# Expert jobs that fetch raw residual rows and finish their tokens in slot order, without a scatter

## The diff under test

The split rows for the gather are now those of h itself, without norm and gain. A job's gather also fetches, by two narrow matmuls with Sel, each slot's norm factor and its token number (slot_info). ACT copies the raw rows to rowB; DVE multiplies them by factor and gain into the rows that are turned (scaled_row). ACT keeps a copy of the raw rows (rowA). A job's results are not scattered: DVE adds them to rowA (z_chunk), ACT squares them (z_square) and takes the root, DVE scales by the final norm and gain (z_out), and GpSimd sends the 128 rows to their places in the output by an indirect transfer, whose indices for unused slots lie out of bounds. For the first three jobs this is done between the first panels of the next job, for the last one at the end. The last job is written out apart and gathers nothing for a next one. The tensors osq, gF, orow and moe_o share memory with parts that are free by then.

```diff
-        yh = moe_r[:, 2 * KT * P:2 * KT * P + 2 * D].rearrange("p (o c) -> p o c", o=2)
+        moe_o = nc.alloc_sbuf_tensor_at("moe_o", [P, 2 * D], F32, offset=arena_at + 4 * 2 * KT * P)
+        orow, gF = moe_o[:, 0:D], moe_o[:, D:2 * D]
+        rowA, rowB = h[:, 0, :], h[:, 1, :]
+        osq = [tmp[:, 1, 2 * DE:2 * DE + BANK], tmp[:, 1, 2 * DE + BANK:2 * DE + 2 * BANK], wk[:, BANK:2 * BANK], wk[:, 2 * BANK:3 * BANK]]
+        INFO, INFOS = 96, 100
...
             with sp.If(extra > GROUPS):
                 job(MOE + GROUPS * JOB, over * PER)
+                sp.wait_ge(out_done, 16 * GROUPS + 16)
             sp.end_ifs()
-            for half in range(2):
-                at = half * (D // 2)
-                for t, done in enumerate((fin_t0, fin_t1)):
-                    sp.wait_ge(done, 2 * half + 2)
-                    sp.dma_start(out[0, t * P:(t + 1) * P, at:at + D // 2], tmp[:, t, at:at + D // 2]).then_inc(out_done, 16)
-
-            sp.wait_ge(out_done, 64)
+            sp.wait_ge(out_done, 16 * GROUPS)
...
-            pool.memset(SelT.bitcast(F32), 0.0).then_inc(tri_ready, 1)
-
-            pool.wait_ge(gain_in, 96)
-            for t in range(TOK):
-                for c in range(NC):
-                    pool.wait_ge(add_done, 16 + t * NC + c + 1)
-                    pool.tensor_tensor(tmp[:, t, c * BANK:(c + 1) * BANK], h[:, t, c * BANK:(c + 1) * BANK],
-                                       gB[:, c * BANK:(c + 1) * BANK], ALU.mult).then_inc(xn_ready, 1)
-            pool.wait_ge(xn_ready, 8)
-            pool.dma_start(gB[:, :], norm_final_g_2.rearrange("(a d) -> a d", a=1).to_broadcast([P, D])).then_inc(gain_in, 16)
-
-            pool.wait_ge(gain_in, 112)
-            for c in range(NC):
-                pool.wait_ge(fin_added, 2 * c + 2)
-                pool.tensor_tensor(tmp[:, 1, c * BANK:(c + 1) * BANK], h[:, 1, c * BANK:(c + 1) * BANK],
-                                   gB[:, c * BANK:(c + 1) * BANK], ALU.mult).then_inc(fin_gained, 1)
+            pool.iota(sti[:, 3:3 + TOK], pattern=[[-P, TOK]], base=2 * T, channel_multiplier=-1).then_inc(tri_ready, 1)
+
+            pool.wait_ge(ssq_ready, 22 + TOK * NC)
+            pool.dma_start(gF, norm_final_g_2.rearrange("(a d) -> a d", a=1).to_broadcast([P, D])).then_inc(final_in, 16)
+
+            def send(jb):
+
+                pool.wait_ge(idx_ready, jb + 1)
+                pool.wait_ge(o_done, jb * NC + NC)
+                pool.indirect_dma_start(out[0, :, :], bass.IndirectOffsetOnAxis(ap=sti[:, 5:6], axis=0), orow, None,
+                                        bounds_check=T - 1, oob_is_err=False).then_inc(out_done, 16)
+
+            for jb in range(GROUPS):
+                send(jb)
+            pool.wait_ge(jobs_ready, 1)
+            extra = nc.gpsimd.value_load(sti[0:1, 0:1], min_val=GROUPS, max_val=GROUPS + 1)
+            with pool.If(extra > GROUPS):
+                send(GROUPS)
+            pool.end_ifs()
...
-                    a.wait_ge(xn_ready, t * NC + q + 1)
-                    a.wait_ge(rscale_ready, t + 1)
-                    fn(tH[:, t, q * BANK:(q + 1) * BANK], tmp[:, t, q * BANK:(q + 1) * BANK], ACT.Copy,
-                       scale=st[:, RS + t:RS + t + 1]).then_inc(thi_ready, 1)
-
-            def gathered(count, q, bank=0):
+                    a.wait_ge(add_done, 16 + t * NC + q + 1)
+                    fn(tH[:, t, q * BANK:(q + 1) * BANK], h[:, t, q * BANK:(q + 1) * BANK], ACT.Copy).then_inc(thi_ready, 1)
+
+            def raw_row(count, q, bank=0):
 
                 a.wait_ge(gath_done, count + (q + 1))
-                fn(tok_rows[:, q * BANK:(q + 1) * BANK].rearrange("s (k p) -> s k p", p=P),
-                   ps[:, bank, :].rearrange("s (p k) -> s k p", p=P), ACT.Copy).then_inc(rows_ready, 1)
+                fn(rowB[:, q * BANK:(q + 1) * BANK], ps[:, bank, :], ACT.Copy).then_inc(raw_rows, 1)
+
+            def rows_home(jb):
+
+                a.wait_ge(raw_rows, jb * 4 + 4)
+                fn(rowA, rowB, ACT.Copy).then_inc(row_home, 1)
+
+            def z_square(count, c):
+
+                a.wait_ge(z_done, count + c + 1)
+                fn(osq[c], orow[:, c * BANK:(c + 1) * BANK], ACT.Square,
+                   accum_out=st[:, SSQ + c:SSQ + c + 1]).then_inc(z_sq, 1)
+
+            def z_root(count):
+                a.wait_ge(z_sum, count)
+                root(st[:, SS:SS + 1], st[:, RT:RT + 1], 1.0 / D, st[:, EPS_AT:EPS_AT + 1])
...
+                z_square(jb * NC, 0)
+                z_square(jb * NC, 1)
+                expert_hi(n, 2)
+                z_square(jb * NC, 2)
+                z_square(jb * NC, 3)
+                expert_hi(n, 3)
+                z_root(jb)
+                expert_hi(n, 4)
+                rows_home(jb)
...
+            def slot_info(jb):
+                v.wait_ge(info_done, jb + 1)
+                V.tensor_copy(st[:, INFOS:INFOS + 2], ps[:, 3, 0:2]).then_inc(info_copied, 1)
+                v.wait_ge(info_copied, jb + 1)
+
+            def scaled_row(count, q):
+
+                v.wait_ge(raw_rows, count + (q + 1))
+                V.scalar_tensor_tensor(out=tok_rows[:, q * BANK:(q + 1) * BANK].rearrange("s (k p) -> s k p", p=P),
+                                       in0=rowB[:, q * BANK:(q + 1) * BANK].rearrange("s (p k) -> s k p", p=P), scalar=st[:, INFOS:INFOS + 1],
+                                       in1=gB[:, q * BANK:(q + 1) * BANK].rearrange("s (p k) -> s k p", p=P),
+                                       op0=ALU.mult, op1=ALU.mult).then_inc(rows_ready, 1)
+
+            def slot_index(jb):
+                if not isinstance(jb, int):
+                    v.wait_ge(out_done, jb * 16)
+                V.tensor_scalar(st[:, INFOS + 2:INFOS + 3], st[:, INFOS + 1:INFOS + 2], -1.0, float(2 * T), ALU.mult, ALU.add).then_inc(idx_sub, 1)
+                v.wait_ge(idx_sub, jb + 1)
+                V.tensor_copy(sti[:, 5:6], st[:, INFOS + 2:INFOS + 3]).then_inc(idx_ready, 1)
+
+            def z_chunk(c, own_too=False):
+                z = V.tensor_tensor(orow[:, c * BANK:(c + 1) * BANK], ps[:, 4 + c, :], rowA[:, c * BANK:(c + 1) * BANK], ALU.add)
+                z.then_inc(z_done, 1)
+
+            def z_total(count):
+                v.wait_ge(z_sq, count * NC)
+                V.reduce_sum(st[:, SS:SS + 1], st[:, SSQ:SSQ + NC], AX_X).then_inc(z_sum, 1)
+
+            def z_inverse(count, done=None):
+                v.wait_ge(root_ready, count + 14)
+                V.reciprocal(st[:, RS:RS + 1], st[:, RT:RT + 1]).then_inc(z_scale, 1)
+
+            def z_out(c):
+                V.scalar_tensor_tensor(out=orow[:, c * BANK:(c + 1) * BANK], in0=orow[:, c * BANK:(c + 1) * BANK],
+                                       scalar=st[:, RS:RS + 1], in1=gF[:, c * BANK:(c + 1) * BANK],
+                                       op0=ALU.mult, op1=ALU.mult).then_inc(o_done, 1)
...
-                v.wait_ge(selT_ready, jb * 2 + 2)
+            def job_rest(jb, n, more=True):
+                v.wait_ge(selT_ready, jb + 1)
                 hidden(n, 8, SLOTW, jb * PER + 1)
-                select(jb + 1)
+                slot_index(jb)
+                if more:
+                    select(jb + 1)
...
+            v.wait_ge(gain_in, 96)
             token_lo(1)
+            slot_info(0)
+            scaled_row(0, 0)
             token_lo(2)
+            scaled_row(0, 1)
+            token_lo(3)
             gathered_lo(0, 0, FIRST_TURN[0])
             lo(MOE, 0)
-            token_lo(3)
+            scaled_row(0, 2)
             gathered_lo(0, 1, FIRST_TURN[1])
+            scaled_row(0, 3)
...
+            def job(jb, more=True):
                 n = jb * JOB + MOE
                 lo(n, 0)
-                result_lo(jb * 4, (0, 1))
                 lo(n, 1)
-                result_lo(jb * 4, (2, 3))
+                v.wait_ge(mm_done, n)
+                v.wait_ge(row_home, jb)
+                z_chunk(0)
+                z_chunk(1)
                 expert_lo(n, 2)
-                take(0, jb * 8, (0,))
+                z_chunk(2)
+                z_chunk(3)
                 expert_lo(n, 3)
-                take(0, jb * 8, (1, 2))
+                z_total(jb)
                 expert_lo(n, 4)
-                take(0, jb * 8, (3,))
+                z_inverse(jb)
                 expert_lo(n, 5)
+                v.wait_ge(z_scale, jb)
+                z_out(0)
                 silu_gate(jb * PER + 1)
-                take(1, jb * 8, (0,))
+                z_out(1)
                 expert_lo(n, 6)
-                take(1, jb * 8, (1, 2))
+                z_out(2)
                 expert_lo(n, 7)
-                take(1, jb * 8, (3,))
+                z_out(3)
                 expert_lo(n, 8)
-                job_rest(jb, n)
-            result_lo(jobs * 4, (0, 1))
+                job_rest(jb, n, more=more)
...
+                if c < NC - 1:
+                    v.wait_ge(y_full, jobs * (NC - 1) + c + 1)
+                else:
```

(245 more changed lines are left out.)

11 lines of the change are left out of this document (3 added, 8 removed).

## The computation

```python
def rms_norm_2(x, g):
    xf = x.astype(jnp.float32)
    y = xf * lax.rsqrt(jnp.mean(xf * xf, axis=-1, keepdims=True) + EPS)
    return (y * g.astype(jnp.float32)).astype(x.dtype)

def hierarchical_moe(x, w_rg, b_rg, w_re, b_re, w_gate, w_up, w_down):
    ...
    hid = jax.nn.silu(jnp.einsum('td,edf->tef', t, w_gate)) * jnp.einsum('td,edf->tef', t, w_up)
    y = jnp.einsum('tef,efd->td', hid * gate[:, :, None], w_down)
    return y.reshape(bsz, s, d)

    # the end of second_block
        h = h + hierarchical_moe(rms_norm_2(h, norm_ffn_g[l]), w_router_group[l], b_router_group[l],
                                 w_router_expert[l], b_router_expert[l],
                                 w_exp_gate[l], w_exp_up[l], w_exp_down[l])
    return rms_norm_2(h, norm_final_g)
```

## Where the time went without the edit

| what | us |
|---|---|
| median of 3 runs | 2336.5 |
| lowest and highest | 2334.69 and 2345.31 |
| profiled execution, its own time | 2335.96 |
| its span | 2334.2 |
| PE busy in the span | 2289.0 (98%) |
| DVE busy in the span | 1610.6 (69%) |
| ACT busy in the span | 1201.7 (51%) |
| PE, DVE, ACT busy from 1900 to 2000 | 100.00, 87.65, 71.04 |
| DMA share from 1900 to 2000 | 0.96 |
| PE busy from 2300 to 2334 | 21.07 |

### One profiled run, no edit

One profiled execution on the slowest core, in us unless ns is written; L12 is line 12 of the kernel. 1 busy time (PEld: TensorE's weight loads), 2 busy tenths in 40 slices (PEclk: granted clock), 3 DMA queues, 4 the chain that ended last, 5 costly groups with the idle time before them and its releaser, 6 DMA issues.

```text
span 2334.2 us, 35052 instructions
## 1 busy us (share of the span) xinstructions
PE 2289.0 (98%) x12241; PEld 1968.0 (84%) x12241; DVE 1610.6 (69%) x1896; ACT 1201.7 (51%) x1230; POOL 229.3 (10%) x107
## 2 busy tenths in 40 slices
PE   9999999999999999999999999999999999999997
PEld 9999788888888878888888888888877878788786
DVE  2989776655555554445596665576468888888887
ACT  4445446444444434344543544443466767767676
POOL 4888101000000000000100000000010000000000
PEclk9999899999999999999999999999999999999999
DMA  7656266767676755555676667654539989899895
GB/s 198 177 157 180 93 198 169 191 185 192 185 193 182 194 163 188 191 196 180 188 209 184 174 183 194 183 177 164 198 142 352 362 318 380 320 357 358 316 380 206
DMA packets 445278, 511.06 MB, mean 219 GB/s; under 512 B 12252, under 2 KB 407188, under 8 KB 410132
## 3 DMA queue, kind: packets, MB, share of 16 engines
q1 hardware_dynamic: 443844, 504.31, 66.8%
q0 software_dynamic: 1104, 5.79, 0.7%
q10 hardware_dynamic: 272, 0.20, 0.0%
HBM read 508.16 MB, written 2.10 MB: 219 GB/s over the span
## 4 chain that ended last, share of the span: by engine, by line
PE 92%; DVE 3%; ACT 2%; issue 2%; DMA 0%; POOL 0%; DVEq 0%; ACTq 0%; SPq 0%; POOLq 0%
PE ps L2266 25%; PE ps L2182 16%; PE ps L2271 13%; PE ps L2473 9%; PE ps L2490 7%; PE ps L2478 5%; PE ps L2102 2%; PE ps L2084 2%; PE ps L2085 2%; PE ps L2342 2%; DVE wlo L1227 1%; ACT whi L671 1%; PE ps L2195 1%; PE ps L2453 1%; PE ps L2025 1%
## 5 line engine op out<-in xcount | busy, mean ns | idle before, releaser
L1227 DVE TENSOR_TENSOR wlo<-raw,whi 128x2048 fp32r<-128x2048 f32 x440 | 1006.9, 2289 | 275.9 <-ACT whi L671 209.5
L671 ACT ACTIVATE whi<-raw 128x2048 fp32r<-128x2048 f32 x292 | 559.0, 1914 | 374.7 <-PE ps L2182 200.1
L2266 PE MATMUL ps<-xT,whi 128*128 128x512 f32 x2656 | 638.0, 391 | 5.3 <-DVE xT L1669 4.3
L2266 PEld LDWEIGHTS ps<-xT,whi 128*128 128x128 f32 x2656 | 487.5, 188 | 99.8 <-issue 4.4
L678 ACT ACTIVATE whi<-raw 128x2048 fp32r<-128x2048 f32 x184 | 353.3, 1920 | 157.9 <-PE ps L2473 102.4
L2271 PEld LDWEIGHTS ps<-xT,wlo 128*128 128x128 f32 x2656 | 343.3, 191 | 14.3
L2271 PE MATMUL ps<-xT,wlo 128*128 128x256 f32 x2656 | 347.6, 283 | 0.0
L928 ACT ACTIVATE wk<-ps 128x256 f32<-128x256 f32 x184 | 68.8, 383 | 451.5 <-PE ps L2271 451.5
L2182 PE MATMUL ps<-whi,act 128*128 128x512 f32 x1120 | 269.0, 393 | 3.2 <-ACT act L846 3.2
L2473 PE MATMUL ps<-whi,moe_r 128*128 128x512 f32 x1024 | 255.8, 392 | 0.5 <-issue 0.5
L2182 PEld LDWEIGHTS ps<-whi,act 128*128 128x128 f32 x1120 | 212.4, 190 | 49.4 <-ACT act L846 3.7
(11 more groups left out here) (310 smaller groups left out, 1930.2 us busy)
## 6 DMA issues: line engine op xcount, KB each, us to landing
raw<-in_w_in SPq DMA_DIRECT2D x72, 1024.0 KB, 5.6
raw<-in_w_exp_gate SPq DMA_DIRECT2D x64, 1024.0 KB, 4.8
raw<-in_w_exp_up SPq DMA_DIRECT2D x64, 1024.0 KB, 4.8
raw<-in_w_exp_down SPq DMA_DIRECT2D x64, 1024.0 KB, 4.8
raw<-in_ffn_w_gate SPq DMA_DIRECT2D x44, 1024.0 KB, 5.6
raw<-in_ffn_w_up SPq DMA_DIRECT2D x44, 1024.0 KB, 5.6
raw<-in_ffn_w_down SPq DMA_DIRECT2D x44, 1024.0 KB, 4.7
raw<-in_conv_w_in SPq DMA_DIRECT2D x32, 1024.0 KB, 6.2
```

The lines of the kernel that those rows point to most:

```text
L671: fn(whi[:, s % 2, :], raw[:, s % RING, :], ACT.Copy).then_inc(hi_ready, 1)
L1227: V.tensor_tensor(wlo[:, s % 2, :], raw[:, s % RING, :], whi[:, s % 2, :], ALU.subtract).then_inc(lo_ready, 1)
L2266: mm(ps[:, bank, :], whi[:, s % 2, at:at + P], xT5[:, k0 + k, :], start=(k == 0), stop=False)
```

## Timing with the edit

New time over old: 1.0159, so slower.

The changed kernel takes 2375.7 us (2374.12 to 2376.08), the kernel before 2336.6 us beside it: ratio 1.0159, 95% interval 1.0143 to 1.0174. It is 39 us slower.

A forecast was written before the change was run, and what follows sets the result against it. In the expert stage PE, ACT and DVE were taken as almost level, the PE at 2.7 us a panel. Savings of 22 us against additions of 24, 12 and 6 gave about +20: 2356 us, range 2324 to 2378.

The forecast's parts named there:

- 42 us of additions: Added time in the later jobs and on DVE: +24 us rounds, +12 us index wait, +6 us scaling.
- 22 of savings: Off the PE's path: scatters about 11 us, last job's gathers and transposes about 5, end of kernel 6; together about -22.
- the rounds: At each later job's head ACT and DVE take turns: 6.2 us against the PE's 2.7; 8 us per job, +24.
- the wait for the index: DVE waits for previous rows to land before writing the next index: 3 to 5 us too late, +12 us.
- 6 us of scaling added: Added scaling on DVE in the first job and at job ends: +6 us.
- The scatters are 11 us on the PE's path: Sixteen scatter matmuls at 0.23 us in each of the three later jobs leave the PE's path: about 11 us saved.
- The last job loses 5 us and the end 6 us: Last job drops four gathers and transposes, about 5 us; shorter path from last expert matmul to output saves 6 us.
- The strongest other way: Two-panel lead and four-panel ring absorb rounds, transfer lands early: about 2320 us; chance of faster 0.2.

## Review

### Why the direction was right and the size too small

The changed kernel is slower, 2375.7 us against 2336.6, because of two new dependences, not because of more work. First, DVE may write the output index of a job only when the previous job's rows have landed; the PE idles 7.2 to 7.5 us for that in each of three jobs and then runs slowly for a panel. With an index column for each job, and nothing else, the kernel took 2355.1 us, 20.5 less. Second, ACT squares the finished sums before it makes the next weight panel's high part (DVE makes the low part from that), so that ACT and DVE go in turns where they went side by side. With the squares and the root one panel later the kernel took 2358.8 us, 16.9 less. With both edits it took 2339.4 us, 36.3 of the 39.1 us.

The prediction, +20 us, was 42 us of additions less 22 of savings. For the two dependences together it had 36 us, and they cost 36.3. That is luck: the rounds were 7 us too high and the wait for the index 8.5 too low. What makes the forecast 19 us too small is the savings. By the other terms, 22 us saved and 6 us of scaling added, the kernel without the two dependences should be 16 us under the kernel before; with both edits it is 3 us over it. Most of the PE time that was taken out was never gained.

The profiled runs show where. The mark of a job is the start of the last panel's low-part matmuls. A job's head runs from the mark of the job before to the end of its own eighth panel, its rest from there to its own mark; heads and rests are sums over the three later jobs, and the end runs from the last mark to the end of the span (us):

| kernel | first job's mark at | heads | rests | end | span |
|---|---|---|---|---|---|
| before | 1878.9 | 87.3 | 349.3 | 18.7 | 2334.2 |
| before, scatters in jobs left out | 1875.9 | 82.1 | 349.4 | 18.7 | 2326.1 |
| changed | 1885.3 | 101.7 | 374.4 | 12.3 | 2373.7 |
| changed, own index column | 1884.3 | 101.6 | 353.9 | 12.4 | 2352.2 |
| changed, squares and root later | 1883.8 | 84.6 | 374.4 | 12.3 | 2355.1 |
| both edits | 1883.4 | 84.7 | 354.6 | 12.3 | 2335.0 |
| both edits, no transfers in mid job | 1884.3 | 84.7 | 346.6 | 12.4 | 2328.0 |

The index column changes the rests alone, by 20.5 us; the later squares change the heads alone, by 17.1. The 3.0 us by which the second kernel's first job ends early are no effect of its edit, which touches later jobs only.

Point by point:

- *The rounds at the job heads cost 8 us per job, 24 us in all.* The mechanism was right; the size was somewhat high. A round took 6.1 us between two panels (the first matmuls of panels 2 and 3 start at 1894.49 and 1900.58), where 6.2 was predicted, and the edit that parts them brings 16.9 us. Part of that is the clock, to which the prediction gave no price: from 1896 to 1908 it was 0.72, and the eight matmuls of panel 3 took 3.78 us instead of 1.98.
- *DVE waits 3 to 5 us too long for the output transfer, 12 us in all.* This term was mis-sized: 20.5 us. The landing was predicted from loads of an earlier stage, up to 7.6 us. The transfer began 1.0 us after the last scaling and took 9.6 us; DVE waited 7.6 to 7.8 us each time. After it the granted clock was 0.55 from 1932 to 1938, so mostly the lower level of 1.2 GHz, and the next twelve matmuls took 2.07 + 3.42 us, where they take 1.07 + 1.98 at a granted clock of 1.00. The clock came down with idle time of the PE, not with the transfer: in the kernel with both edits, which has the same transfers, the granted clock from 1780 to 2300 us is 1.00, in the changed one 0.96. The Trainium skill, DMA: Bandwidth & Descriptors, section Anatomy of one DMA — SWDGE (gpsimd) path, gives 2.0 us plus the bytes by 436 GB/s, an estimate of 3.2 us for half a megabyte. The trace does not agree: the last transfer, with no weights under way, landed in 4.4 us, and the three among weights in 9.6 to 9.7, three times the estimate.
- *Scaling the rows on DVE costs 6 us.* The first job ended 6.4 us later in the changed kernel, and 4.5 to 5.4 us later in the four edited ones, which scale the same way. The scaling reads and writes permuted and took 1.12 to 1.16 us for 512 columns, where one that is not permuted takes 0.75; four of these stand in DVE's chain there. This part has no experiment; it is read from the trace, and the spread of the five kernels is variation between runs.
- *The scatters are 11 us on the PE's path.* This saving hardly came. Left out of the kernel before, the scatters of the three later jobs gave 5.2 us, all at the heads. In the new kernel with both edits the heads are only 2.6 us shorter than before: the PE idles 3.0 us in each (1.3 before), 1.6 of them behind ACT, which loads a function table, takes the root and copies a row there. ACT changes its table twice per job for the root, 1.28 us each. The Trainium skill, ScalarE activation tables: per-element evaluation and per-set limits, section What a function is on this engine, gives 1283 ns for such a change; the trace agrees. What the tables alone cost the PE was not tried.
- *The last job loses 5 us and the end 6 us.* Right: the last job took 6.2 us less than its neighbours in the same kernel, and the end 12.3 us instead of 18.7. The working took the old end as 18.5 us, where its own times give 18.3; that changes nothing.
- *What the sum left out* is the feed of weights. The three output transfers in mid job take from the weight stream. Without them the kernel with both edits takes 12 us less by its runs (8.0 us in the rests, by the profiles), and ACT waits 17 us for panels instead of 62. The prediction named the transfer's latency but gave its bytes no price.

For the three later jobs the profiles give most of the account: 16 us were to be saved there (11 of scatters, 5 in the last job), and with both edits 2.7 were lost. Of this difference of 18.7 us the transfers are 8.0 and the heads 8.4; 2.3 us stay open.

The strongest other way, that ACT and DVE, two panels ahead of the PE, and the ring of four panel buffers absorb the rounds, did not hold. DVE's low part takes 2.29 us of a panel's 2.72; an engine that is 85% busy has 0.4 us of slack per panel, and cannot take a 6 us round.

Open: what the 8 to 12 us of the transfers are made of. The rows sent in mid job are about 1.5 MB by the DMA packets of three transfers, some 4 us at the stream's rate, by estimate; the rate that the engines reach while busy fell as well, from 383 to 360 GB/s over the 20 us behind the first transfer. Whether the direction of the traffic, the packets or the queue does it was not tried.

### What to carry to other kernels

Where three engines run level, count the order and not only the work: for every operation that is moved between engines, write down which panel the consumer works on while it waits, and place the reader a panel behind the writer. A buffer of one word (an index) that a slow transfer reads can cost as much as a large one; give it a slot for each use. Before PE work is counted as gain, look whether the feed and the engines before the PE have room at that place, and price every new transfer inside a saturated stream by what it takes from the stream. A sum that comes out right may hold two errors that cancel: check its terms one by one.

### What the hardware showed that was not expected

An indirect output transfer of one job's rows, about half a megabyte, took 9.6 to 9.7 us to land among weight loads and 4.4 us alone. Over 40 us behind the first one's start, in the kernel with an index column for each job and the squares later, the DMA engines moved 358 GB/s, against 378.5 in the same stretch without it, at about the same busy share (0.975 and 0.97). Twelve matmuls of 512 columns after 7.5 us of idling ran at a granted clock of 0.55 over 6 us: 3.42 us for eight, instead of 1.98.
